# Turning h earlier in the last layer-0 round, and the forget-gate columns beside the value product

**Trace summary.** How to read it: one execution, slowest core, us unless ns; L and a number is a source line. 1 busy time by engine, 2 the same in 40 slices (tenths; PEclk the granted TensorE clock), 3 DMA queues, 4 the chain that set the end, 5 groups by cost and what they waited for, 6 DMA issues and landing times.

```text
span 1240.2 us, 12800 instructions
## 1 busy us (share of the span) xinstructions
PE 889.9 (72%) x5329; PEld 453.4 (37%) x5329; DVE 201.9 (16%) x524; ACT 144.6 (12%) x320; POOL 79.3 (6%) x143
## 2 busy tenths in 40 slices
PE   8999995656565657367999999983727475565655
PEld 6655642222221213132776874641303121212222
DVE  2051311011010101010221252410101010101012
ACT  1343200000000000000210062200000000000002
POOL 1000076000000000000000000360000000000000
PEclk9999998778787878778989999997869696878789
DMA  9853679999999999999973335499999999999995
GB/s 347 293 225 134 273 286 429 428 427 427 428 429 428 429 429 426 429 428 408 387 285 136 138 133 205 149 429 427 426 430 428 427 430 428 428 430 427 428 420 236
DMA packets 65615, 444.22 MB, mean 358 GB/s; under 512 B 11657, under 2 KB 11665, under 8 KB 45090
## 3 DMA queue, kind: packets, MB, share of 16 engines
q1 hardware_dynamic: 65058, 443.57, 87.0%
q10 hardware_dynamic: 512, 0.02, 0.0%
HBM read 442.51 MB, written 1.05 MB: 358 GB/s over the span
## 4 chain that ended last, share of the span: by engine, by line
PE 47%; DMA 46%; SPq 2%; DVE 2%; issue 1%; ACT 1%; DVEq 0%
DMA ring<-in_expert_w_down_dram 17%; DMA ring<-in_expert_w_up_dram 16%; DMA ring<-in_expert_w_gate_dram 14%; PE ps L909 10%; PE ps L727 9%; PE ps L739 7%; PE ps L934 6%; PE ps L751 4%; PE ps L894 2%; SPq L467 2%; PE ps L963 1%; PE ps L952 1%; PE ps L946 1%; PE ps L858 1%; PE ps L1073 1%
## 5 line engine op out<-in xcount | busy, mean ns | idle before, releaser
L909 PE MATMUL ps<-ring,area 128*32 128x512 f32 x1792 | 230.9, 674 | 176.7 <-DMA ring<-in_expert_w_up_dram 161.1
L934 PE MATMUL ps<-ring,area 128*32 128x512 f32 x1024 | 141.7, 711 | 110.0 <-DMA ring<-in_expert_w_down_dram 107.3
L909 PEld LDWEIGHTS ps<-ring,area 128*32 128x32 f32 x1792 | 64.3, 122 | 333.9 <-issue 324.2
L934 PEld LDWEIGHTS ps<-ring,area 128*32 128x32 f32 x1024 | 37.9, 128 | 198.4 <-issue 191.0
L1580 DVE TENSOR_TENSOR h<-h,ps 128x512 f32<-128x512 f32 x64 | 44.0, 688 | 307.1 <-PE ps L952 307.1
L963 PE MATMUL ps<-area,xn 128*128 128x128 f32 x512 | 67.2, 294 | 29.4 <-DVE area L1548 15.6
L739 PE MATMUL ps<-ring,xT 128*128 128x512 f32 x192 | 83.7, 594 | 0.0
L1570 DVE TENSOR_TENSOR area<-area,ps 128x512 f32<-128x512 f32 x16 | 11.0, 687 | 429.9 <-PE ps L909 402.8
L963 PEld LDWEIGHTS ps<-area,xn 128*128 128x128 f32 x512 | 64.1, 207 | 41.2 <-DVE h L1580 25.4
L727 PE MATMUL ps<-xT,ring 128*128 128x256 f32 x256 | 58.8, 393 | 0.9 <-issue 0.9
L952 PE MATMUL ps<-area 128*128 128x512 f32 x128 | 59.4, 605 | 0.0
(11 more groups left out here) (234 smaller groups left out, 653.1 us busy)
## 6 DMA issues: line engine op xcount, KB each, us to landing
ring<-in_expert_w_down_dram SPq DMA_DIRECT2D x64, 2048.0 KB, 21.6
ring<-in_expert_w_gate_dram SPq DMA_DIRECT2D x62, 2048.0 KB, 19.8
ring<-in_expert_w_up_dram SPq DMA_DIRECT2D x62, 2048.0 KB, 22.3
ring<-in_gla_w_in_dram SPq DMA_DIRECT2D x6, 2048.0 KB, 19.3
ring<-in_kv_w_dram SPq DMA_DIRECT2D x4, 2048.0 KB, 20.3
ring<-in_fox_w_in_dram SPq DMA_DIRECT2D x4, 2048.0 KB, 19.8
ring<-in_gla_w_out_dram SPq DMA_DIRECT2D x2, 2048.0 KB, 10.8
area<-in_expert_w_gate_dram SPq DMA_DIRECT2D x2, 2048.0 KB, 10.4
```

Source lines behind the costliest of these rows:

```text
L909: mm = pe.matmul(PS[quarter(j), a, :], xgT[:, c, quarter(j)], ws[j][:, c, :], start=(c == 0), stop=(c == DC - 1))
L934: mm = pe.matmul(PS[quarter(j), 2 + half, :], hidT[:, f, quarter(j)], w, start=(f == 0), stop=(f == FC - 1))
```

**Starting point.**

| what | value |
|---|---|
| time, median of 3 runs (lowest to highest) | 1239.92 us (1235.4 to 1242.15) |
| the profiled execution, own time and span | 1241.93 us, 1240.2 us |
| PE busy, share of the span | 889.9 us, 72% |
| chain that ended last: PE, DMA | 47%, 46% |
| DMA rate in the page's slice from 558 to 589 us | 408 GB/s |
| last layer-0 gate products start | 558.02 us |
| first key product starts | 606.50 us |
| first scores product starts | 711.43 us |

**Reference program.**

```python
def shared_kv(h, kv_norm, kv_w, kv_b_f):
    b_, s_, _ = h.shape
    proj = rmsnorm(h, kv_norm) @ kv_w
    k, v, f = jnp.split(proj, [FOX_WIDTH, 2 * FOX_WIDTH], axis=-1)
    ...
    log_f = jax.nn.log_sigmoid((f + kv_b_f).astype(jnp.float32))
    c = jnp.cumsum(log_f, axis=1).transpose(0, 2, 1)
    return k, v, c

def fox_mixer(x, k, v, c, w_in, w_out):
    q, og = jnp.split(x @ w_in, [FOX_WIDTH], axis=-1)
    ...
    o = forgetting_attention(q, k, v, c).reshape(b_, s_, FOX_WIDTH)
    return (o * jax.nn.sigmoid(og)) @ w_out

# in each expert
hb = jax.nn.silu(xb @ w_gate[e]) * (xb @ w_up[e])
return hb @ w_down[e]
```

**Change tried.** Five edits. (1) In the last layer-0 round both blocks that turn h stand between the gate and the up products, after silu has read the gate bank, and no longer inside the down stage. (2) For that the turned h lies in banks 0, 4, 5 and 7, the quarters' sums in banks 6, 1, 2 and 3, and the jobs behind them have new banks. (3) The ten small products of `stay_awake` now run ahead of the last down part of this round too; they write bank 6. (4) The first key products wait for two of the four additions to h, and the wait for all four follows behind them. (5) The forget-gate columns are multiplied in `v_and_f`, one after each chunk of the first value product, and their running sum `f_c` comes after the values; VectorE takes all four key jobs before the forget gate.

```diff
--- before.py
+++ after.py
@@ -99,11 +99,11 @@
     add(["g_r10", "g_oT0", "g_oT1", "g_r11", "g_y00", "g_y01"], [0, 2, 3, 1, 4, 5])
     add(["g_oT2", "g_oT3", "g_y10", "g_y11"], [0, 1, 6, 7])
     router(0)
-    add([f"f_k{i}" for i in range(4)], [6, 7, 2, 3])
-    add(["f_rb", "f_f", "f_c"], [0, 1, 0])
-    add(["f_v00", "f_v01", "f_v10", "f_v11"], [7, 4, 5, 6])
-    add([f"f_q{i}" for i in range(4)], [7, 0, 1, 2])
-    add(["f_g0", "f_g1"], [3, 4])
+    add([f"f_k{i}" for i in range(4)], [6, 1, 2, 3])
+    add(["f_rb"], [0])
+    add(["f_v00", "f_f", "f_v01", "f_v10", "f_c", "f_v11"], [7, 4, 5, 6, 0, 1])
+    add([f"f_q{i}" for i in range(4)], [2, 3, 7, 0])
+    add(["f_g0", "f_g1"], [4, 5])
     for i in range(FH + 4):
         if i == EARLY:
             add(["f_g2", "f_g3"], [5, 6])
@@ -140,8 +140,8 @@
 XN = {"g": 1}
 
 
-TURNED = (0, 1, 4, 5)
-SUMMED = (6, 7, 2, 3)
+TURNED = (0, 4, 5, 7)
+SUMMED = (6, 1, 2, 3)
 
 
 
@@ -740,6 +740,22 @@
                                        start=(c == 0), stop=(c == DC - 1))
                     full(mm, name)
 
+            def v_and_f(names, i):
+
+
+                await_piece(i)
+                pe.wait_ge(sem("wf_in"), 32)
+                w = ring[:, i % RING, :].rearrange("p (c n) -> p c n", c=DC)
+                forget = fill("f_f")
+                for t, name in enumerate(names):
+                    b = fill(name)
+                    for c in range(DC):
+                        x = kvT[:, c, t * P:(t + 1) * P]
+                        mm = pe.matmul(b[:, :], x, w[:, c, :], start=(c == 0), stop=(c == DC - 1))
+                        mf = pe.matmul(forget[:, t * FH:(t + 1) * FH], x, wf[:, c, :], start=(c == 0), stop=(c == DC - 1))
+                    full(mm, name)
+                full(mf, "f_f")
+
             def out_part(tag, i, src, half, t, u):
 
                 await_piece(i + half)
@@ -910,7 +926,7 @@
                                            start=(c == 0), stop=(c == DC - 1))
                     mm.then_inc((ph.gate_full, ph.up_full)[a], 1)
 
-                def down(rd, meets_fox):
+                def down(rd):
 
                     ws = []
                     for f in range(FC):
@@ -922,10 +938,8 @@
                             ws.append(home.rearrange("p (c d) -> p c d", c=FC))
                     for f in range(FC):
                         if rd.split_down:
-                            if meets_fox and f in (2, 3):
-                                turn_h_before(f - 2)
-                            elif f == FC - 1:
-                                stay_awake(PS[:, 0, :], WAKE["down"])
+                            if f == FC - 1:
+                                stay_awake(PS[:, 6, :], WAKE["down"])
                             pe.wait_ge(*ws[f][1:])
                         for half in range(2):
                             n = slice(half * HALF, (half + 1) * HALF)
@@ -972,6 +986,10 @@
                         split_gate_and_up(rd, r)
                     else:
                         whole_gate_or_up(rd, r, 0)
+                        if meets_fox:
+                            pe.wait_ge(ph.silu_done, ph.number(rd, 1))
+                            for t in range(TC):
+                                turn_h_before(t)
                         whole_gate_or_up(rd, r, 1)
                     pe.wait_ge(ph.hid_ready, ph.number(rd, 1))
                     pe.wait_ge(ph.wselT_ready, ph.number(rd, 1))
@@ -981,7 +999,7 @@
                     mm.then_inc(ph.hid_turned, 1)
                     pe.wait_ge(ph.hidT_ready, ph.number(rd, 1))
                     pe.wait_ge(ph.y_ready, at_round(r, 2, 0))
-                    down(rd, meets_fox)
+                    down(rd)
                     if not meets_fox:
                         for q in range(QUARTERS):
                             pe.wait_ge(ph.y_ready, at_round(r, 2, q // TC + 1))
@@ -1017,8 +1035,9 @@
 
             pe.wait_ge(sem("kvT_left"), 2)
             pe.wait_ge(sem("kvT_right"), 4)
+            pe.wait_ge(main[0].h_added, (ROUNDS - 1) * QUARTERS + 2 + START)
+            down_cols(["f_k0", "f_k1"], FOX_BASE, kvT)
             pe.wait_ge(main[0].h_added, ROUNDS * QUARTERS + START)
-            down_cols(["f_k0", "f_k1"], FOX_BASE, kvT)
             pe.wait_ge(sem("foxT_left"), 2)
             pe.wait_ge(sem("foxT_right"), 4)
             b = fill("f_rb")
@@ -1026,20 +1045,13 @@
             for t in range(TC):
                 mm = pe.matmul(b[:, t * P:(t + 1) * P], upto[:, P:2 * P], rstd_d[:, t, :], start=True, stop=True)
             full(mm, "f_rb")
-            b = fill("f_f")
-            pe.wait_ge(sem("wf_in"), 32)
-            for t in range(TC):
-                for c in range(DC):
-                    mm = pe.matmul(b[:, t * FH:(t + 1) * FH], kvT[:, c, t * P:(t + 1) * P], wf[:, c, :],
-                                   start=(c == 0), stop=(c == DC - 1))
-            full(mm, "f_f")
             down_cols(["f_k2", "f_k3"], FOX_BASE + 1, kvT)
+            v_and_f(["f_v00", "f_v01"], FOX_BASE + 2)
+            along_cols(["f_v10", "f_v11"], FOX_BASE + 3, kvT)
             b = fill("f_c")
             await_evacuated(pe, "f_f")
             pe.matmul(b[0:FH, 0:T], lf_n[:, 0, :], upto[:], start=True, stop=False)
             full(pe.matmul(b[0:FH, P:T], lf_n[:, 1, :], upto[:, 0:P], start=False, stop=True), "f_c")
-            along_cols(["f_v00", "f_v01"], FOX_BASE + 2, kvT)
-            along_cols(["f_v10", "f_v11"], FOX_BASE + 3, kvT)
             down_cols(["f_q0", "f_q1"], FOX_BASE + 4, foxT)
             down_cols(["f_q2", "f_q3"], FOX_BASE + 5, foxT)
             down_cols(["f_g0", "f_g1"], FOX_BASE + 6, foxT)
@@ -1636,7 +1648,7 @@
                                       rstd_bc[:].unsqueeze(1).to_broadcast([P, 2, T]), ALU.mult), f"f_g{i}")
 
             dve.wait_ge(sem("qk_halves"), 1)
-            for i in range(2):
+            for i in range(4):
                 split_heads(k_f, "k", i)
             await_full(dve, "f_f")
             dve.wait_ge(sem("wf_in"), 32)
@@ -1647,8 +1659,6 @@
             dve.wait_ge(sem("f_soft"), 1)
             freed(v.scalar_tensor_tensor(out=lf_n[:], in0=z_f[:], scalar=0.0, in1=soft_f[:], op0=ALU.min,
                                          op1=ALU.subtract), "f_f")
-            for i in range(2, 4):
-                split_heads(k_f, "k", i)
             for i in range(2):
                 for t in range(TC):
                     await_full(dve, f"f_v{i}{t}")
```

**After the run.** New time over old: 0.9932, so faster.

The changed kernel takes 1232.13 us (median of 9 runs, 1230.21 to 1233.43) against 1241.05 us for the kernel before (9 runs, 1235.4 to 1243.4), measured together. The ratio is 0.9932, with a 95% interval from 0.9916 to 0.9949: faster by 0.7%. The profiled execution took 1230.21 us with a span of 1228.5 us; that of before took 1241.93 us with a span of 1240.2 us.

A forecast was written before the change was run, and what follows sets the result against it. TensorE was taken to bound the kernel where the change acts. Turning h -4.0, the keys' shorter wait -0.9, forget columns 0 and the clock behind the forget block -2.8 sum to -7.7 us: 1232.2 us, range 1228 to 1238.

The forecast's parts named there:

- the three gains of the sum: Over the whole change: turning h -4.0 us, earlier keys -0.9, full clock in the keys -2.8; together -7.7.
- the turning: Last layer-0 round: turning h between gate and up, -8.2 +3.7 -2.1 +2.6 us, sum -4.0.
- the shorter wait of the keys: Before the first key products: they need not await the last two additions to h, -0.9 us.
- the waking products: Before the last down part: ten small products come back, 20 passes of 0.13 us, +2.6 us.
- The clock in up: Last layer-0 up products: the clock no longer falls in the gap, up takes about 7.5 us, -2.1.
- The last down weights: End of the down stage: last piece lands near 591.4 us, TensorE reaches it near 592.4, so no loss.
- The forget columns beside the value product: First value product: loads stay, at most half hidden, 0 to -2.1 us, counted as 0.
- The later chain of the forget gate: After the values: the forget gate's later chain has tens of microseconds of room.
- the clock behind the forget block: 64 passes after the forget block: 16.85 us at half clock become 14.05 with the columns mixed in, -2.8 us.
- The way to a slower kernel: First value product: alternating 512 and 16 columns halves the clock, 14 us more, 1246 us; chance of slower 0.05.

**Why the prediction was right, and where a step of it was not.**

Measured were 1232.13 us against a forecast of 1232.2 us. That the two agree to a tenth of a microsecond is luck: one of the three gains of the sum, 2.8 of its 7.7 us, does not come with every execution, and the kernel with the turning alone was as fast as the whole change. The forecast also started from 1239.92 us, where the kernel before measured 1241.05 us beside the changed one.

**The main cause is the turning of h between gate and up.** With it alone, the forget part undone, the kernel took 1231.77 us, ratio 0.9947 (0.9925 to 0.9968). It fills an idle wait of 5.28 us for the up weights with work that used to stand in the down stage. From the kernel's start the first key product came at 599.75 to 602.61 us in five profiles that turn h early, against 605.43 to 606.50 us in four whose gap is left idle, 4.9 us earlier in the mean. In the first profiles of the changed kernel and of the one before, the time from the last layer-0 gate products to the first key product fell from 48.48 us to 43.03 us. TensorE is busy without a pause from there to the scores, so the gain stays.

**The size of that term.** The forecast was -4.0 for the turning and -0.9 for the shorter wait of the keys, -4.9 together. Measured are -5.45 us from gate to keys in the profiled pair, and -2.8 to -6.5 us between the single profiles of the two sorts, so that the agreement of -4.9 with the mean above is closer than the profiles can show. The parts in the pair: the two blocks of 4.08 us became one of 7.90 us (forecast 8.2); up ran in 7.07 us (forecast about 7.5) and ended 0.6 us later after its gate than before (23.00 against 22.36 us); the waking products took 2.50 us (2.6); the 0.94 us in front of the keys went (0.9). For that last part the traces show the order: in the kernel before the keys start at 606.50 us, behind the last addition to h, which runs from 605.60 to 606.29 us; in the changed kernel they start at 599.75 us and the last addition at 599.96 us.

**The clock in up.** Forecast -2.1, from an up that no longer follows an idle gap. With small products put into the gap and nothing moved, up took 7.07 us, with the clock at 1.00, in place of 9.61 us, with 5.00 us of it at 0.50. In a second profile of the kernel before up took 8.56 us, so the term is worth 1.5 to 2.5 us. This step held. The Trainium skill, "TensorE: Matmul & The Clock Gate", section "Part 1: The HAM clock gate", says the gate follows how busy TensorE has been of late; the traces agree, since up was slow behind an idle gap of 3.85 to 5.45 us in four profiles and fast behind busy work in six.

**The last down weights.** They were expected near 591.4 us and TensorE near 592.4 us, so without a wait. TensorE was there at 589.84 us and waited 0.66 us, until 590.50 us. It did not change the sum much, but in that execution the stage was already bound by the transfer. In the four other profiles that turn h early there was no such wait.

**The forget columns beside the value product.** Forecast 0, at most -2.1. From first key to first scores product the kernel took 101.50 us with the block on its own and 101.51 us with the columns between the value products, with the clock full in both. So 0 was right: the 17.20 us of the mixed product hold 64 weight loads, 32 for the values and the 32 of the block. The later chain of the forget gate had the room that was forecast, since TensorE never paused there.

**The step that failed: the clock behind the forget block, counted at -2.8.** The prediction took the 16.85 us of the keys for something that the block of 16-column products does to the clock each time. It is a matter of the execution. The kernel before, profiled once more, ran the same block in 3.64 us and the same keys in 14.06 us, with the clock full. Among five profiles with a block of 32 such passes on its own (two of before, two with h turned early, one with the gap filled) one shows the fall. Whether the narrow columns are its cause is supported and not proven: with the block three times as long the clock fell to 0.50 inside it, and with 128 columns in place of 16, under the same 96 weight loads, it stayed at 1.00, in one profile each. Mixing the columns in was worth 3.4 us against the profile with the fall (104.93 against 101.51 us) and nothing against the others. Alone it made the kernel 0.998 of before, interval 0.996 to 1.0001.

**What fills the rest of the sum.** The profiled pair differs by 11.7 us: 5.45 from gate to keys, 3.42 from the clock behind the forget block, 1.62 in a stretch after the scores where the kernel before met one more fall of the clock in the first gather of layer 1 (5.44 us against 3.81 us), and 1.30 from before the change. The 1.30 us count with the turning all the same: in the kernel before an earlier gate start would have gone into the wait for the up weights, which ended at 570.77 us in both of its profiles. The gather's 1.62 us belong to the execution: when the kernel before was profiled again, that gather took 3.81 us.

How often falls come can't be told from two profiles, but the mean granted clock of every timed execution bears on it. Of 17 executions of the kernel before, nine had 0.864 to 0.868 and a median of 1242.3 us, and eight had 0.869 to 0.873 and a median of 1238.2 us; the profile with the two falls had 0.866, the one without them 0.872. All eight executions of the turning alone had 0.869 or more, and all nine of the changed kernel 0.871 or more; of ten with the forget part alone, two had 0.866 and 0.868. So part of the gain is likely that low-clock executions no longer come, and turning h early may make them rarer by itself. No run tests that, and how the 8.9 us between the medians split between the earlier keys and the falls stays open; the turning alone brought 6.6 us by its ratio (4.0 to 9.3 by the interval), 8.4 us by the medians.

**The way to a slower kernel** was that wide and narrow products in turn would halve the clock. It did not happen: 17.20 us of that mixture had a granted clock of 1.00.

**What to carry to other kernels.**

Where TensorE waits for weights, look for work further back in its order whose inputs are ready; it is paid for in the wait, and here the product behind the wait ran at full clock too. Before a slow stretch is charged to the instructions in front of it, profile the same kernel twice: a fall of the clock that one profile shows need not be in the next, and a term of the sum should then be its price times its frequency. Measure such a gain from a point that the change does not move: the stretch from gate to keys differed by 2.6 us between two profiles of one kernel, the start of the keys by 1.1 us. Narrow products mixed into wide ones saved none of their loads here.

**What the runs showed of the hardware.**

- Falls of the clock differ between executions of one kernel. The same 64 key passes took 16.85 and 14.06 us in two profiles of the kernel before, the same gather 5.44 and 3.81 us. The Trainium skill, "TensorE: Matmul & The Clock Gate", section "Part 1: The HAM clock gate", says of the warm-up that the window in which the gate watches TensorE is free-running, so that one kernel meets a different number of slow products from run to run. The pairs agree that executions of one kernel differ; that this is the reason no run here shows.
- The clock can fall while weight loads keep TensorE occupied. With 96 passes of 16 columns it was 0.50 in a stretch with loads back to back (PEld 9.00 of 9.00 us); with 128 columns and the same loads it was 1.00 for 10.60 us. It also fell in the turning of h, 128 columns a pass, in three of five profiles (mean 0.78); in the changed kernel it was 0.50 there from 568 to 571 us, with PEld at 7.76 of 7.90 us in the block.
- A low clock does not slow all passes alike. Turning h, with its strided h as the stationary operand (the one that is loaded as weights), took 7.90 us at a mean clock of 0.78 and 7.88 us at full clock (the turning alone). The contiguous loads of the forget block went from 0.11 to 0.20 us for a pass at half clock.
- The passes with a strided stationary operand were slow: 0.25 us for each pass of the turned h (7.90 us for 32), against 0.11 us for the forget block's contiguous ones (3.64 us for 32). No run changed the stride alone. The Trainium skill, "TensorE: Matmul & The Clock Gate", section "LDWEIGHTS (loading the stationary operand)", gives the load as columns divided by 1.2, an estimate of 107 ns for 128 columns. The contiguous passes agree, the strided ones take more than twice that, and there the measurement decides.
